# Moving the split of a projection weight block behind the probability product on GpSimd, in a decoder trunk kernel

### What is the reference?

```python
h = rmsnorm(x, g_norm) * (1.0 + scale[:, None, :]) + shift[:, None, :]       # 1024 x 1024
z = h @ w_in                                                                 # 33 blocks of 128 columns here
q_sb, k_sb, v_sb, q_fx, k_fx, v_fx, g_path, f_logit = jnp.split(z, split_points, axis=-1)
# stick-breaking heads, strictly causal
a = where(causal, exp(log_sigmoid(z_ts) + sum of log_sigmoid(-z_tj) for s < j < t), 0);  o_sb = a @ v_sb
# forgetting heads
p = softmax(where(causal, q.k * d**-0.5 + cum_q - cum_k, -inf));                         o_fx = p @ v_fx
y = concat(rmsnorm(o_sb, g), rmsnorm(o_fx, g)) * silu(g_path)
out = rmsnorm(x + (1.0 + gate) * (y @ w_out), g_final)
```

### Which lines change?

In the stick-breaking pairs the making of the `hi` part, done at units 0, 4, 8 and 12 of the pair, moves from ahead of `sb_probs(g + 2)` to behind it (at unit 0 also behind `gate_pair`, a product of 1024 columns, and behind `fx_probs` where there is one). The `lo` part of the pair's first block moves from unit 1 to unit 0. In the forgetting pairs the order stays. No work is added or left out.

```diff
-    LO_BEHIND = (1, 5, 8, 13)
+    LO_BEHIND = (0, 5, 8, 13)
...
             for g in range(UNITS):
                 p, i = g // STEPS, g % STEPS
-                b = N_FIRST + 4 * p + i // 4 + 1
-                if is_sb(g) and i % 4 == 0:
-                    split_hi(b)
                 if g + 1 < UNITS and not is_sb(g + 1):
                     fx_probs(g + 1)
                 if g + 2 < UNITS and is_sb(g + 2):
                     sb_probs(g + 2)
                 if i == 0 and p >= 1:
                     gate_pair(p - 1)
                 if i == 3 and p >= 3:
                     add_squares(p - 1)
+                b = N_FIRST + 4 * p + i // 4 + 1
                 if b < len(blocks):
 
-                    if not is_sb(g) and i % 4 == 0:
+                    if i % 4 == 0:
                         split_hi(b)
                     if i in LO_BEHIND if is_sb(g) else i % 4 == 0:
                         split_lo(b)
```

### What did one profiled run look like?

The page is one execution under the profiler, slowest core; times in us unless marked ns, Lnnn a source line. Parts: engine busy times, 40 slices in busy tenths (PEclk is TensorE's granted clock), DMA queues, the critical chain, the costliest instruction groups (busy, mean ns, idle before and its releaser), DMA issues.

```text
span 724.0 us, 10803 instructions
## 1 busy us (share of the span) xinstructions
PE 689.1 (95%) x3830; PEld 575.6 (80%) x3830; DVE 483.3 (67%) x993; ACT 425.8 (59%) x885; POOL 367.0 (51%) x329
## 2 busy tenths in 40 slices
PE   2889989999999999999999999999999999999995
PEld 0667877888888888888888888888888888888884
DVE  3977995976475758555757585557576855555566
ACT  5875756864576647755766576557565757233222
POOL 1020374467884563689846537867476663321100
PEclk9999989999999999999999999999999999999998
DMA  9942141323342310333332102454222088882222
GB/s 353 409 174 88 58 132 44 90 101 117 117 146 70 106 48 12 101 117 138 126 99 77 58 1 88 146 176 175 74 88 96 23 290 267 290 249 96 73 117 116
DMA packets 35463, 93.14 MB, mean 129 GB/s; under 512 B 4297, under 2 KB 5961, under 8 KB 34898
## 3 DMA queue, kind: packets, MB, share of 16 engines
q1 hardware_dynamic: 28450, 73.71, 29.0%
q0 software_dynamic: 5376, 14.68, 6.4%
q10 hardware_dynamic: 1584, 4.05, 1.4%
HBM read 68.81 MB, written 23.63 MB: 128 GB/s over the span
## 4 chain that ended last, share of the span: by engine, by line
PE 75%; DVE 8%; POOL 6%; ACT 5%; issue 4%; DMA 1%; DVEq 0%; SPq 0%; ACTq 0%; POOLq 0%
PE psum L1598 13%; PE psum L1697 12%; PE psum L1599 12%; PE psum L1606 12%; PE psum L1685 8%; PE psum L1661 6%; PE psum L1630 4%; PE psum L1629 4%; DVE work L1250 2%; POOL work L704 1%; DVE work L1158 1%; POOL w_lo L650 1%; PE psum L1633 1%; POOL w_lo L652 1%; POOL w_hi L644 1%
## 5 line engine op out<-in xcount | busy, mean ns | idle before, releaser
L1598 PE MATMUL psum<-h_hi,w_hi 128*128 128x512 f32 x448 | 185.1, 413 | 0.3
L1599 PE MATMUL psum<-h_lo,w_hi 128*128 128x512 f32 x448 | 176.7, 394 | 0.0
L704 POOL TENSOR_TENSOR work<-work 128x127 f32<-128x127 f32 (+3 forms) x64 | 83.3, 1302 | 144.3 <-DVE work L1250 141.5
L956 ACT ACTIVATE pt_hi<-psum 128x512 fp32r<-128x512 f32 (+1 forms) x192 | 87.4, 490 | 83.0 <-PE psum L1661 80.6
L1311 DVE TENSOR_TENSOR pt_lo<-psum,pt_hi 128x512 fp32r<-128x512 f32 (+1 forms) x192 | 100.7, 552 | 47.1 <-ACT pt_hi L956 45.6
L1606 PE MATMUL psum<-h_hi,w_lo 128*128 128x512 f32 x448 | 121.4, 393 | 0.0
L1250 DVE TENSOR_TENSOR_SCAN work<-work 128x128 f32<-128x128 f32 (+3 forms) x64 | 97.7, 1527 | 28.3 <-ACT work L917 27.9
L1606 PEld LDWEIGHTS psum<-h_hi,w_lo 128*128 128x128 f32 x448 | 84.7, 189 | 19.5
L1598 PEld LDWEIGHTS psum<-h_hi,w_hi 128*128 128x128 f32 x448 | 84.5, 189 | 15.5 <-issue 0.8
L1599 PEld LDWEIGHTS psum<-h_lo,w_hi 128*128 128x128 f32 x448 | 84.7, 189 | 14.8
L710 POOL TENSOR_SCALAR work<-work,small 128x128 f32<-128x128 f32 (+3 forms) x64 | 47.9, 750 | 87.1 <-DVE small L1273 86.9
(11 more groups left out here) (187 smaller groups left out, 1333.6 us busy)
## 6 DMA issues: line engine op xcount, KB each, us to landing
w_raw<-in_w_blocks SPq DMA_DIRECT2D x30, 512.0 KB, 4.1
w_split_scratch<-work SPq DMA_DIRECT2D x16, 512.0 KB, 3.0
work<-in_x SPq DMA_DIRECT2D x12, 512.0 KB, 7.7
work<-in_w_ada_t SPq DMA_DIRECT2D x10, 512.0 KB, 7.3
y_split_scratch<-work SPq DMA_DIRECT2D x10, 512.0 KB, 3.5
v_stack_early<-in_w_ada_t SPq DMA_DIRECT2D x8, 512.0 KB, 3.2
work<-forget_scratch SPq DMA_DIRECT2D x8, 512.0 KB, 5.1
work<-in_w_out SPq DMA_DIRECT2D x16, 256.0 KB, 2.9
```

The source lines that it names most:

```text
L704: nc.gpsimd.tensor_tensor(U[g % 2][:, 0:n - 1], U[g % 2][:, 0:n - 1], R[g % 2][:, 1:n], ALU.mult).then_inc(s_prob, 1)
L956: nc.scalar.activation(pt_hi[:, a:e, (g % 2) * P:(g % 2 + 1) * P], bank, ACT.Copy).then_inc(s_thi, 1)
L1598: nc.tensor.matmul(bank, hi, h_hi[:, c_, cols], start=(c_ == 0), stop=False)
L1599: nc.tensor.matmul(bank, hi, h_lo[:, c_, cols], start=False, stop=False)
```

### How long did it take before?

| | before |
|---|---|
| three runs, us | 725.78, 724.13, 720.84 |
| median, us | 724.13 |
| the profiled execution's own time, us | 725.78 |
| its span in the trace, us | 724.0 |
| TensorE matmul busy | 689.1 us, 95% of the span |
| TensorE weight load busy | 575.6 us, 80% |
| VectorE busy | 483.3 us, 67% |
| ScalarE busy | 425.8 us, 59% |
| GpSimd busy | 367.0 us, 51% |
| granted TensorE clock, mean | 0.99 |
| GpSimd line 644 (`hi` of a weight block) | 28 times, 1.04 / 1.06 / 4.18 us least / median / most |
| GpSimd lines 650 and 652 (`lo`, two halves) | 28 times each, medians 1.30 and 1.30 us, most 2.66 and 2.44 us |
| GpSimd line 644 idle until `w_raw` had landed | 12.1 us in 9 times |

### Did it help?

The kernel now needs 0.53% more time.

| | before | after |
|---|---|---|
| median, us | 723.99 (12 runs, 720.77 to 725.86) | 727.22 (12 runs, 725.43 to 728.93) |
| ratio after to before | | 1.0053, 95% interval 1.0037 to 1.0068 |
| profiled execution's own time / span, us | 725.78 / 724.0 | 726.27 / 724.5 |
| TensorE's waits for the product at the line `sb_probs` | 2.4 us, 2 times | 5.0 us, 6 times |
| idle after which unit 6's transposes began, pair 0 | 2.14 us | below what the view lists |

The change made the kernel slower: by 3.2 us from median to median, and by 0.5% in the ratio. The two profiled executions are closer to each other than the medians, because the one of before is among the slowest of its kernel; that turns out to matter. The kernel before spreads by 5 us.

A forecast was written before the change was run, and what follows sets the result against it. TensorE, busy for 95% of the span, was taken as the bound. A gap of 2.1 us and a slow stretch of 2.8 us, together 4.9 us, were to be won and nothing lost: 719.4 us forecast, between 716.3 and 723.6.

The forecast's parts named there:

- TensorE bounds the kernel; the new order is worth only what TensorE waits for: Whole kernel: TensorE busy 95% of the span, GpSimd 51%; reordering GpSimd gains only time TensorE waits for it.
- The 2.14 us wait and the slow stretch in pair 0 go, 4.9 us won: Pair 0, product for unit 6 goes ahead of hi: 2.1 us of gap and 2.8 us of slow stretch won.
- 0.7 us of slack is left at the pair starts and nothing is lost: Unit 0 of pairs 2, 4, 6: unit 3's product ends at 238.7 us, ahead of TensorE's transposes at 239.43.
- The rival that named contention of this kind: Stretched GpSimd operations stall TensorE about 1 us in each of three pairs, each with 2.8 us slow: 730.6; no separate chance.
- The gain may be given back further on in pair 0: Later in pair 0, weights and conditioning columns come at their transfers' pace, so some gain may go; no size given.
- The hi part's user comes two units later, in time: Pair 0: hi is made while TensorE works on, and is ready for its user two units later; no size given.

### Why was the prediction wrong: a slack counted with undisturbed durations, and a gain read from one execution?

The main cause of the loss: a weight block is split on GpSimd into a hi part (one operation) and a lo part (two halves), and at the start of pairs 2, 4 and 6 GpSimd now makes all three ahead of the probability product of unit 3 (`sb_probs`, line 704). TensorE waits 1.17 us for that product each time, and with what follows loses 1.4 us a pair, 4.2 us in all. With the lo part alone put back to unit 1 these waits were gone and the kernel took 722.94 us, 4.3 less than the changed one. With the change made at these three places alone the waits were back, and it took 3.4 us more than the kernel before (725.91 against 722.56).

- **"TensorE bounds the kernel; the new order is worth only what TensorE waits for"**: right, as far as the traces go. The 4.2 us at the three places are waits of TensorE and what follows them.
- **"The 2.14 us wait and the slow stretch in pair 0 go, 4.9 us won"**: the mechanism was right for the profiled execution, where the changed kernel was 5.26 us ahead at 212 us of the span, 0.6 us of that from the start of the launch. As a term of the sum it failed, since two more traces of the unchanged kernel, at 721.18 and 720.46 us, had no such wait. Against the first of them the changed kernel was 0.9 us ahead at 212 us, 0.6 of it from the start of the launch, so the new order had won 0.3. The one execution that was read took 725.78 us, near the top of its kernel's range of 720.6 to 726.7. There the weights landed at 97.5 us and the hi part, begun just as VectorE began a scan, took 4.18 us; where they landed at 95.9 it took 1.84.
- **"0.7 us of slack is left at the pair starts and nothing is lost"**: this step failed. It took the operations at the durations that they had at their old places: hi 1.05 us, product 1.09. At the new places they took 1.94 and 2.24, 2.04 us more together, as each began under a scan of VectorE. Taking 2.04 from 0.7 leaves a wait of 1.3 us; 1.17 was measured. The rival that named contention of this kind was priced with a slow clock behind each wait, for a total of 730.6 us. The waits came as it said, but with the change the clock from 222 to 600 us stayed at 1.00, so each cost 1.4 us and not 3.8. The term put at nothing measured 4.2 us.
- **"The gain may be given back further on in pair 0"**: partly, as far as one trace shows. With the lo part back at unit 1, which leaves the new place of hi, the traced execution (722.71 us) had started 0.6 us ahead of the unchanged one of 721.18 us and was 0.3 behind it at 213 us of the span, 0.4 at 570, and 1.5 at the end. So it lost 0.9 us ahead of pair 2, where its waits for products of pair 0, which now stand behind a hi part, are 0.8 us longer (1.25 and 0.33 against 0.76). The larger part, 1.1 us, it lost behind 570 us, at the turn to the output products near 600 us.
- **"The hi part's user comes two units later, in time"**: in time it was, as no wait of TensorE for a weight block is among those of the changed kernel; by the program's order the user comes four units later.
- The sum itself: 724.13 less 4.9 is 719.2, and 719.4 was forecast; the 0.2 us don't matter here.

Where the changed kernel's profiled execution (726.27 us) lies against the unchanged one of 721.18 us can be followed along the 12 value matmuls that stand in both chains: 0.9 us ahead at 212 us, 0.5 behind at 248, 3.3 behind at 573, and 5.1 behind at the end. The three starts cost 1.4, 1.4 and 1.6 us (0.25 of the last is another small wait, near 542 us), and 1.8 us more is lost behind 573 us. There TensorE waits 1.08 us for the output weights, and the granted clock of 600 to 610 us is 0.66 against 0.84. The slowest transfer of their hi part took 15.2 us with the change and 14.8 with the lo part back at unit 1, where TensorE waited 0.91 us; in the six other traces, none with the hi part moved in all stick-breaking pairs, it took 13.4 to 13.8 us and TensorE didn't wait for it. That points to the new order of hi as a second, smaller cause; no run moved it in the last stick-breaking pair alone, so it is not shown.

The measured difference of 3.2 us is smaller than these 5.1 by luck of the draw: of the 12 runs of the unchanged kernel that were measured beside the changed one 7 took 723.8 us or more, of all its 51 runs 17 (medians 723.99 and 721.62).

Why an operation is slow at one place and not at another: in the trace of after the hi part starts at 228.67 us and the next operation at 230.69, while the scan of 512 columns ends at 229.78. Take the time until the scan's end off and 0.8 to 0.9 of the usual 1.05 us is left. The slow hi part of 4.18 us began 0.15 us ahead of a scan of 2.01 us and ran through it and through a product of two SBUF tensors of 1.19 us; 4.18 less 3.20 is 0.98. So GpSimd does nearly nothing while these run. Next to the operation that reads one operand from PSUM (`SCALAR_TENSOR_TENSOR stacks<-psum,stacks`) a product of 511 columns kept 1.09 us. It goes the other way too: the scan of 512 columns took 1.83 us, its start lying 0.72 us ahead of the end of GpSimd's 2.40 us gate product.

The Trainium skill, SBUF — State Buffer, "Who interferes with whom", says that a VectorE instruction with two SBUF inputs contends with a GpSimd one that reads SBUF, that one with at most one SBUF input doesn't outside the two-port modes, and that issue order decides who blocks. The trace agrees, with the 1.94 against 1.05 us of the hi part, begun 0.72 us behind the scan, and the undisturbed 1.09 us beside the PSUM reader. Who will block can't be read from rows that start this close: the hi part of 4.18 us starts 0.15 us ahead of the scan's row and was held up, as was one that starts 0.22 us ahead (4.25 us, with the change at the pair starts alone), while one that starts 0.23 us ahead kept its 1.05 us and the scan took 2.69 (with only the lo part moved).

Open: why the kernel with only the lo part moved had a median of 724.22 us without waits for the product at the pair starts, whether the new order of hi delays the output weights, and what decides in which executions the transfers of pair 0 land late.

### What carries over to other kernels?

An operation that is moved on GpSimd must be priced for its new neighbours: list what VectorE runs there, and add the remaining time of each operation with two SBUF inputs that it would meet, before a slack of under a microsecond is counted on. For the two operations here that gives 2.16 and 2.43 us, where 1.94 and 2.24 were measured. When a weight split waits for a transfer, moving it behind the urgent product is sound, but only as many pieces of it should go ahead of the next urgent product as the slack holds; here hi alone was harmless, the two lo halves alone made no wait there either, and all three did. And where a kernel's runs spread by 5 us, a wait in one trace is a term with a probability: take a second trace, start the sum from the run that was profiled, and compare a change with runs enough of both kernels.

### What did the runs show of the hardware?

- GpSimd's 1024-column copy took between 1.04 and 4.18 us in the same kernel, by VectorE's work beside it.
- A wait of TensorE of just over 2 us was followed by a stretch of some microseconds at 1.2 GHz, the lower of the two clock levels, in some traces and not in others. After 2.14 us at 105 us of the kernel before the granted clock was 0.50 from 105 to 110 us and 0.83 from there to 115; after 2.14 and 2.33 us near 144 us, with only the lo part moved and with hi moved at one unit, it was 0.66 from 145 to 150; with the change at the pair starts alone a wait of 2.12 us came at 105 us too, and the clock behind it stayed at 1.00. After the waits of 1.17 us it stayed at 1.00 each time.
- Of two operations that began within 0.25 us of each other, one on VectorE and one on GpSimd, sometimes the one and sometimes the other took longer: hi 4.18 and the scan 2.01 us in one trace, hi 1.05 and the scan 2.69 in another.
- Taking away a wait behind one late transfer can expose the next: with the wait at unit 6 gone, one of 2.33 us stood at unit 14.
